# First gated-linear-unit slot loaded in the last state-space turn, and its first pair of products put ahead of the row tiles

## The diff under test

Slot 0 gets a tensor of its own (`wraw0`), allocated ahead of the state-space block, and a semaphore that both blocks know (`landed0`); SyncE issues its two transfers in the state-space block behind the last turn's transfers, and no longer at the start of the first-layer block. TensorE runs pair 0 first, then the adaLN rows, and the row tiles stand in groups of 3, 2, 2, 1 and 1 between half pairs, all of them in banks 6 and 7, each waiting for the copy of the tile before it. ScalarE's order follows: both cuts, sigmoid 0, then copies and sigmoids in turn, with the cut of slot 2 ahead of the last two copies. GpSimd waits for VectorE's low part of slot 0 ahead of its own first cut.

```diff
--- before.py
+++ after.py
@@ -589,6 +589,8 @@
                                  kb[:, :, (L - 1 - s) * GC:(L - 1 - s) * GC + P]).then_inc(tz_in, 16)
                 for n in range(1, ADA_PER):
                     load_ada(i * ADA_PER + ADAS + n)
+            for dst, src in glu_halves(a, m.wraw0[:], 0):
+                sp.dma_start(dst, src).then_inc(m.landed0, 16)
             sp.wait_ge(st_copied, 2)
             for half, re in ((0, "re"), (1, "im")):
                 cols = slice(half * NP, (half + 1) * NP)
@@ -854,11 +856,11 @@
 
 
 
-    def __init__(self, nc, c, name):
-        sb = lambda n, d=F32: c.enter_context(nc.sbuf_tensor(f"{name}_{n}", [P, 2, KT * WC], d))
-        self.raw, self.hi, self.lo = sb("wraw"), sb("whi", F32R), sb("wlo", F32R)
+    def __init__(self, nc, c, name, first, first_landed):
+        sb = lambda n, d=F32, s=(P, 2, KT * WC): c.enter_context(nc.sbuf_tensor(f"{name}_{n}", list(s), d))
+        self.raw, self.hi, self.lo = (first[:], sb("wraw1", F32, (P, KT * WC))[:]), sb("whi", F32R), sb("wlo", F32R)
         signal = c.enter_context(semaphores(nc))
-        self.landed = [signal(f"{name}_landed0"), signal(f"{name}_landed1")]
+        self.landed = [first_landed, signal(f"{name}_landed1")]
         self.hi_ready, self.lo_ready = signal(f"{name}_hi_ready"), signal(f"{name}_lo_ready")
 
     def load(self, sp, n, pieces, free=None, count=None):
@@ -879,13 +881,13 @@
         act.wait_ge(self.landed[slot % 2], self.landed_by(slot))
         if done is not None:
             act.wait_ge(done, count)
-        act.copy(self.hi[:, n % 2], self.raw[:, slot % 2]).then_inc(self.hi_ready, 1)
+        act.copy(self.hi[:, n % 2], self.raw[slot % 2]).then_inc(self.hi_ready, 1)
 
     def cut_lo(self, pool, n, slot=None):
 
         slot = n if slot is None else slot
         pool.wait_ge(self.hi_ready, n + 1)
-        pool.tensor_tensor(self.lo[:, n % 2], self.raw[:, slot % 2], self.hi[:, n % 2].bitcast(F32),
+        pool.tensor_tensor(self.lo[:, n % 2], self.raw[slot % 2], self.hi[:, n % 2].bitcast(F32),
                            ALU.subtract).then_inc(self.lo_ready, 1)
 
     def wait_landed(self, pe, slot):
@@ -921,9 +923,9 @@
                            ALU.mult, ALU.add).then_inc(free, 1)
 
 
-def glu_halves(a, st, t):
-
-    view = st.raw[:, t % 2].rearrange("p (h k n) -> p h k n", h=2, n=P)
+def glu_halves(a, raw, t):
+
+    view = raw.rearrange("p (h k n) -> p h k n", h=2, n=P)
     return [(view[:, h], w[0].rearrange("(k p) n -> p k n", p=P)[:, :, t * P:(t + 1) * P])
             for h, w in enumerate((a["ssm_w_glu_a"], a["ssm_w_glu_b"]))]
 
@@ -1088,8 +1090,6 @@
         tiles = [(m.xsum[0:ST, 0:D], a["x_sample"].rearrange("b t f -> (b t) f"), SEQ, ST)]
         tiles += [(xrows[:, t, :], a["x_prompt"][0, t * P:(t + 1) * P, :], t * P, P) for t in range(SEQ // P)]
         row_in = [S(f"row_in{t}") for t in range(len(tiles))]
-        BEFORE = 4
-        row_bank = lambda t: 2 + 2 * (t % 3) if t < BEFORE else 6
         tiles_for = [1 + -(-min(SEQ, (n + 1) * CH) // P) for n in range(NCH)]
         arows = m.tail[0:LATE, 0:NC2 * P].rearrange("r (b f) -> r b f", b=NC2)
         blk = c.enter_context(nc.Block())
@@ -1131,7 +1131,7 @@
         def pieces(n):
 
             if n < W1:
-                return glu_halves(a, st, n)
+                return glu_halves(a, st.raw[n % 2], n)
             if n < KV0:
                 e, j = divmod(n - W1, 4)
                 if j < 2:
@@ -1142,11 +1142,10 @@
                 what, s = order[n - KV0]
                 s += KS * (what == "v")
                 parts, src = KT, (wq if what == "q" else wk)[:, :, s * WC:(s + 1) * WC]
-            return [(st.raw[:, n % 2].rearrange("p (k n) -> p k n", k=parts), src)]
+            return [(st.raw[n % 2].rearrange("p (k n) -> p k n", k=parts), src)]
 
         @blk.sync
         def _(sp):
-            st.load(sp, 0, pieces(0))
             for t, (dst, src, _, _) in enumerate(tiles):
                 sp.dma_start(dst, src).then_inc(row_in[t], 16)
                 if t == 3:
@@ -1210,6 +1209,7 @@
                                        ALU.subtract).then_inc(hid_lo, 1)
 
             pool.memset(m.x[:, :, SEQ + ST:NT], 0.0).then_inc(pads, 1)
+            pool.wait_ge(st.lo_ready, 1)
             st.cut_lo(pool, 1)
             for t in range(KT - 2):
                 add_glu(t * NCH, (t + 1) * NCH)
@@ -1262,15 +1262,19 @@
                 for t in range(first, last):
                     _, _, start, n = tiles[t]
                     act.wait_ge(rows_turned, t + 1)
-                    act.mul(m.x[:, :, start:start + n], m.ps[:, row_bank(t):row_bank(t) + 2, :].rearrange("p u (k q) -> p (u k) q", q=P)[:, :, 0:n],
+                    act.mul(m.x[:, :, start:start + n], m.ps[:, 6:8, :].rearrange("p u (k q) -> p (u k) q", q=P)[:, :, 0:n],
                             ALPHA).then_inc(rows_copied, 1)
 
-            keep_rows(0, 2)
             st.cut_hi(act, 0)
-            keep_rows(2, 5)
             st.cut_hi(act, 1)
-            keep_rows(5, len(tiles))
-            for p in range(21):
+            sigmoid(0)
+            keep_rows(0, 3)
+            sigmoid(1)
+            keep_rows(3, 7)
+            sigmoid(2)
+            st.cut_hi(act, 2, pair_done, glu_end[0])
+            keep_rows(7, len(tiles))
+            for p in range(3, 21):
                 sigmoid(p)
                 if p + 1 in glu_end:
                     st.cut_hi(act, pairs[p][0] + 2, pair_done, p + 1)
@@ -1434,8 +1438,6 @@
                 st.wait_cut(pe, t)
                 if p >= 3:
                     pe.wait_ge(pair_out, p - 2)
-                elif p >= 1:
-                    pe.wait_ge(rows_copied, BEFORE)
                 hi, lo = halves(st.hi[:, t % 2]), halves(st.lo[:, t % 2])
                 for k in range(KT):
                     q = three_pass(pe, m.ps[:, 2 * (p % 3) + j, 0:CH], (hi[j][:, k], lo[j][:, k]),
@@ -1499,7 +1501,7 @@
                         pe.wait_ge(modulated, 1)
                     if what == "q":
                         st.wait_landed(pe, KV0 + n)
-                        w = st.raw[:, (KV0 + n) % 2].rearrange("p (k n) -> p k n", k=KT)
+                        w = st.raw[(KV0 + n) % 2].rearrange("p (k n) -> p k n", k=KT)
                     else:
                         st.wait_cut(pe, cut_of[n])
                         w = st.parts(cut_of[n], KT)
@@ -1527,27 +1529,32 @@
 
                 src, _, _, n = tiles[t]
                 pe.wait_ge(row_in[t], 16)
-                if t >= BEFORE - 1:
-                    pe.wait_ge(rows_copied, t if t >= BEFORE else t - 2)
-                b = row_bank(t)
+                if t >= 1:
+                    pe.wait_ge(rows_copied, t)
                 for k in range(KT):
-                    q = pe.transpose(m.ps[:, b + k // 4, (k % 4) * P:(k % 4) * P + n], src[:, k * P:(k + 1) * P], m.ident[0:n, 0:n])
+                    q = pe.transpose(m.ps[:, 6 + k // 4, (k % 4) * P:(k % 4) * P + n], src[:, k * P:(k + 1) * P], m.ident[0:n, 0:n])
                 q.then_inc(rows_turned, 1)
 
-            for t in range(BEFORE):
-                turn_row(t)
-            glu_half(0, 0)
-            pe.wait_ge(rows_copied, BEFORE)
+            def turn_rows(first, last):
+                for t in range(first, last):
+                    turn_row(t)
+
+            glu(0)
             pe.wait_ge(arows_in, 16 * NC2)
             for b in range(NC2):
                 q = pe.transpose(m.ps[:, 7, b * LATE:(b + 1) * LATE], arows[:, b, :], m.ident[0:LATE, 0:LATE])
             q.then_inc(arows_turned, 1)
-            glu_half(0, 1)
+            glu_half(1, 0)
             pe.wait_ge(mods_read, 1)
-            for t in range(BEFORE, len(tiles)):
-                turn_row(t)
-                p, j = divmod(t - BEFORE + 2, 2)
-                glu_half(p, j)
+            turn_rows(0, 3)
+            glu_half(1, 1)
+            turn_rows(3, 5)
+            glu_half(2, 0)
+            turn_rows(5, 7)
+            glu_half(2, 1)
+            turn_rows(7, 8)
+            glu_half(3, 0)
+            turn_rows(8, len(tiles))
             glu_half(3, 1)
             for p in range(4, 21):
                 glu(p)
@@ -2121,6 +2128,7 @@
         sb = lambda n, s, d=F32: c.enter_context(nc.sbuf_tensor(n, s, d))
         m = Mem()
         m.stored = c.enter_context(nc.semaphore("outputs_stored"))
+        m.landed0 = c.enter_context(nc.semaphore("first_landed0"))
         m.ps = c.enter_context(nc.psum_tensor("ps", [P, 8, 512], F32))
         m.ident, m.ones = sb("ident", [P, P]), sb("ones", [P, P])
         m.eps = sb("eps", [P, 1])
@@ -2144,8 +2152,9 @@
                         with nc.sbuf_tensor("wada", [P, 2 * NSL, KT, WC], F32, side="right") as m.wada:
                             params_block(nc, a, m)
                     m.hhi, m.hlo = (ch.enter_context(nc.sbuf_tensor(n, [P, KT, NT], F32R)) for n in ("hhi", "hlo"))
```

(3 more changed lines are left out.)

## The computation

```python
    y = y.reshape(nb, t, D_MODEL).astype(u.dtype)
    g = jax.nn.gelu(y)
    out = (g @ w_glu_a) * jax.nn.sigmoid(g @ w_glu_b)
...
        x = _layer_norm(ALPHA * x + (1.0 + gate_m) * out, p['ln_g'][layer, 0], p['ln_b'][layer, 0])
        h = x * (1.0 + scale_f) + shift_f
        hid = jnp.square(jax.nn.relu(h @ p['mlp_w1'][layer]))
```

## Baseline

| what | value |
|---|---|
| median of 3 runs | 1914.75 us |
| profiled execution: its own time | 1920.29 us |
| its span on the slowest core (core 1) | 1918.3 us |
| spans of the 8 cores | 1896.9 to 1918.3 us |
| mean granted TensorE clock, by core | 0.948 to 0.956 |
| busy share of the span: PE / PEld | 91% / 81% |
| busy share: DVE / ACT / POOL | 37% / 21% / 31% |
| HBM traffic over the span | 91 GB/s |

### Profiler output for the unedited kernel

One profiled execution on the slowest core, in us unless ns is written; L12 is line 12 of the kernel. 1 busy time (PEld: TensorE's weight loads), 2 busy tenths in 40 slices (PEclk: granted clock), 3 DMA queues, 4 the chain that ended last, 5 costly groups with the idle time before them and its releaser, 6 DMA issues. The chain is left out here.

```text
span 1918.3 us, 26605 instructions; the slowest of 8 cores (1896.9 to 1918.3 us)
## 1 busy us (share of the span) xinstructions
PE 1736.7 (91%) x11377; PEld 1559.5 (81%) x11377; DVE 718.6 (37%) x1326; ACT 402.1 (21%) x608; POOL 600.6 (31%) x593
## 2 busy tenths in 40 slices
PE   5669898886999999999999999999989999487997
PEld 1536555555999889999999999999989999357997
DVE  7556566751211545141323232222274111382202
ACT  1112322222211451213021212122142000051000
POOL 2066665540233333424242323233531010320000
PEclk9679999997999999999999999999999999788998
DMA  9075676746111002111112111111111121535990
GB/s 236 7 209 161 180 192 193 187 112 174 42 53 45 23 23 67 44 45 45 45 45 66 45 44 45 44 45 44 45 44 31 32 82 45 137 89 172 270 323 15
DMA packets 168232, 179.60 MB, mean 94 GB/s; under 512 B 11553, under 2 KB 151393, under 8 KB 168116
## 3 DMA queue, kind: packets, MB, share of 16 engines
q1 hardware_dynamic: 165380, 170.47, 30.6%
q0 software_dynamic: 2384, 7.21, 1.5%
q10 hardware_dynamic: 352, 0.23, 0.0%
HBM read 171.84 MB, written 1.84 MB: 91 GB/s over the span
## 5 line engine op out<-in xcount | busy, mean ns | idle before, releaser
L903 PE MATMUL ps<-hhi,first_whi 128*128 128x344 f32 x1344 | 436.2, 325 | 9.9 <-DVE pair L1326 3.6
L905 PE MATMUL ps<-hlo,first_whi 128*128 128x344 f32 x1344 | 432.2, 322 | 0.0
L904 PE MATMUL ps<-hhi,first_wlo 128*128 128x344 f32 x1344 | 432.1, 322 | 0.0
L888 POOL TENSOR_TENSOR first_wlo<-first_wraw,first_whi 128x2048 fp32r<-128x2048 f32 x47 | 216.9, 4614 | 431.4 <-ACT first_whi L882 431.4
L903 PEld LDWEIGHTS ps<-hhi,first_whi 128*128 128x128 f32 x1344 | 255.4, 190 | 12.1 <-issue 8.7
L904 PEld LDWEIGHTS ps<-hhi,first_wlo 128*128 128x128 f32 x1344 | 255.2, 190 | 0.9 <-issue 0.2
L905 PEld LDWEIGHTS ps<-hlo,first_whi 128*128 128x128 f32 x1344 | 255.2, 190 | 0.0
L903 PE MATMUL ps<-kk,first_whi 128*128 128x344 f32 x768 | 247.1, 322 | 1.7 <-POOL first_wlo L888 1.1
L905 PE MATMUL ps<-kk,first_whi 128*128 128x344 f32 x768 | 245.5, 320 | 0.0
L904 PE MATMUL ps<-kk,first_wlo 128*128 128x344 f32 x768 | 244.3, 318 | 0.0
L882 ACT CAST first_whi<-first_wraw 128x2048 fp32r<-128x2048 f32 x48 | 91.5, 1905 | 413.8 <-PE ps L905 322.9
(11 more groups left out here) (415 smaller groups left out, 2325.4 us busy)
## 6 DMA issues: line engine op xcount, KB each, us to landing
wada<-w_ada_in SPq DMA_DIRECT2D x48, 1024.0 KB, 7.5
first_wraw<-mlp_w_in SPq DMA_DIRECT2D x32, 1024.0 KB, 5.4
e_raw<-mlp_w_in SPq DMA_DIRECT2D x32, 1024.0 KB, 19.4
wada<-w_ada_kv_in SPq DMA_DIRECT2D x8, 1024.0 KB, 5.6
first_wraw<-w_kv_in SPq DMA_DIRECT2D x8, 1024.0 KB, 6.5
xnat<-x_prompt_in SPq DMA_DIRECT2D x8, 512.0 KB, 5.7
tz<-low SPq DMA_DIRECT2D x64, 64.0 KB, 2.8
first_wraw<-ssm_w_glu_a_in SPq DMA_DIRECT2D x8, 512.0 KB, 4.2
```

Source lines behind the costliest of these rows:

```text
L888: pool.tensor_tensor(self.lo[:, n % 2], self.raw[:, slot % 2], self.hi[:, n % 2].bitcast(F32), ALU.subtract).then_inc(self.lo_ready, 1)
L903: pe.matmul(out, lhs[0], rhs[0], start=first, stop=False)
L904: pe.matmul(out, lhs[1], rhs[0], start=False, stop=False)
L905: return pe.matmul(out, lhs[0], rhs[1], start=False, stop=last)
```

## On the chip

New time over old: 0.996, so close to no change.

| | before | after |
|---|---|---|
| device time, median | 1916.4 us (8 runs) | 1909.47 us (8 runs) |
| ratio to before | 1 | 0.996, 95% interval 0.9949 to 0.9972 |
| profiled execution: slowest core | 1918.3 us | 1906.3 us |
| spans of the eight cores, mean | 1908.9 us | 1902.8 us |

The ratio is a gain of about 7.7 us (5.4 to 9.8 us of 1916.4).

The account below looks back on a forecast made before the run. TensorE (91% busy) was taken as the bound. Start 446.1, work 37.3, sample and adaLN rows 1.0, bank waits 4 and clock 3 end pair 3 at 491.4, 9.4 us earlier; 9 kept, so 1906 us, range 1899 to 1914.

Parts of the forecast that it names:

- its larger chance (0.53): Whole kernel's time: within 0.5% of before had chance 0.53, faster by over 0.5% had 0.42, slower 0.05.
- The first product comes when the two cuts are done: Start of the first-layer block: slot 0 already there, cuts of 1.89 and 2.29 us, first product at about 446.1.
- The wait of pair 3 goes: TensorE ahead of pair 3: held up for the first gate because ScalarE's first sigmoid follows the last row copy; no separate size.
- Waits for the single pair of PSUM banks, about 4 us: Rows 2, 4 and 6 each wait for the preceding row's copy, 1.02 us and a handover; about 4 us in all.
- Half clock, about 3 us, once: TensorE's start from idle: granted clock lowered as after the earlier 3.60 us idleness, about 3 us lost, counted once.
- The sum, 9.4 us: End of pair 3: 446.1 + 37.3 + 1.0 + 4 + 3 = 491.4 instead of 500.8, 9.4 us earlier.
- Nearly all of it reaches the end: Behind pair 3 TensorE is the limit, so nearly all the gain should reach the kernel's end; 9 us kept.
- The way to no gain: Clock falls again after each of three waiting groups of rows, about 3 us each; gain gone, 1915 us.

## Looking back

### Why the prediction was right

The prediction was 1906 us with a range of 1899 to 1914 us, and its larger chance (0.53) stood on a change within 0.5%; 1909.47 us was measured, at a ratio of 0.996 (0.9949 to 0.9972).

**The main cause.** The change removes idle time of TensorE at two places between the state-space turns and the GLU's fourth pair: ahead of the first product, and ahead of pair 3, which waited 3.60 us for the first gate and on seven of eight cores ran at half clock behind that wait. Ahead of the first product the kernel before waited 10 to 12 us for its first row tile, whose transfer stood behind that of the first weight slot, and then 1.2 to 2.9 us for that slot's low part; the change waits there for the slot alone, 8.2 to 8.5 us. By themselves the early load took 3.9 us and the early sigmoid 5.3 us off the stretch from the turn's end to the sigmoid of pair 3 (62.43 us before). With both, and the first slot cut first, but the rows left where they were, it was 49.59 us. The change reached 55.19 us, because its new order of row tiles, with all of them in one pair of banks, gives 5.6 us back. What remains, 7.2 us, agrees with the measured 7.7 us (5.4 to 9.8).

**The first product comes when the two cuts are done: held.** The prediction had cuts of 1.89 and 2.29 us right at the block's start, so 8.7 us from the turn's end to the first product; it was 8.95 us on the mean of the cores (20.55 before). What held TensorE up before was more than the slot, which alone was named: its longest wait, 10 to 12 us, was for the first row's transfer behind that of the slot, and with only the load moved it was 5.8 to 7.6 us. With the load put back at the block's start, in the new order, TensorE waited 14.0 us on one core and the stretch was 61.04 us, so the order needs the early load.

**The wait of pair 3 goes: held, and it was worth about as much as the early load.** The prediction told of it in one sentence and gave it no price of its own. With the sigmoids of the change put back behind the row copies the 3.60 us wait returned on all eight cores and the stretch was 60.56 us, 5.4 us longer; with the load put back it was 5.9 us longer. Put into the kernel before alone, the early sigmoid, one moved line, brought 5.3 us and the early load 3.9 us.

**Waits for the single pair of PSUM banks, about 4 us: right.** Each row tile that directly follows a prompt row waited 1.21 us for the copy of the one before (1.02 us of copy and the handover), the one behind the short sample row 0.38 us. TensorE's waits after the first product sum to 4.4 us on the mean. 0.4 us of that were not foreseen: on three cores it waited 0.72 to 1.27 us for VectorE, which stood still behind a subtraction of GpSimd. With that subtraction held back no core waited there, and the stretch was 54.38 us.

**Half clock, about 3 us, once: nearly right in size.** Pair 0 took 9.5 us on the slowest core, about 2 us more than the 7.54 us of a pair at full clock. Behind the first group of rows the clock fell a second time on four of eight cores; on the slowest one the last row of the group took 1.85 us instead of 1.06 and the half pair behind it 4.76 us instead of 3.77. Of the 46.24 us from first product to sigmoid, the 38.3 us of work at full clock and 4.4 us of waits leave 3.6 us for half clock and handovers.

**The sum, 9.4 us, was too large by 2.2 us.** It took its "before" from the slowest core alone: 63.4 us from turn to sigmoid there, 62.43 us on the mean, which is 1.0 us. The other 1.2 us are the small misses above (0.3 us at the start, 0.4 in the waits, 0.6 in the clock and handovers). From slowest core to slowest core the stretch fell from 63.4 to 56.3 us, 7.1 us, and there the miss lies in the same three terms (0.4, 0.7 and 1.2 us).

**Nearly all of it reaches the end: held, as far as the runs show.** The MLP and the projections behind the stretch took 692.3 and 225.1 us before and 692.3 and 225.3 us after. Attention and the last layer took 1.7 and 0.6 us longer, in one execution of each kernel, where single cores of before differ by up to 10 us in attention; the 7.7 us of the whole runs shows no such loss.

**The way to no gain: partly seen.** The strongest way that the prediction named to a time that isn't faster was half clock behind each of three groups of rows; it came behind one group, on half the cores. What the prediction didn't see is that the row order costs more than it brings: it counted its waits as the price of an early first product, and didn't price the other way, to transpose the first four rows while their weights are being cut. With the rows put back into their old places and banks TensorE transposed them in that time, the first product came at 14.46 instead of 8.95 us, and yet pair 3 ended 5.6 us earlier. From the first product on it took 35.13 instead of 46.24 us, since four row turns (an estimate: 3.5 us), 4.4 us of waits and most of the 3.6 us of half clock and handovers were no longer between the products, against a start 5.5 us later.

### What to carry to other kernels

Price a reordering part by part, and against the neighbouring orders too, not only against the kernel before: here one moved sigmoid, an early load and an early cut of the slot brought 12.8 us together with the old row order, about 3.6 us more than load and sigmoid alone add up to, and the new row order gave 5.6 us of it back. Look at what stands ahead of the first consumer in an in-order engine's queue: a 0.46 us sigmoid behind nine row copies held TensorE up for 3.60 us and cost 5.3 us. And don't move work out of a stretch that is idle anyway: the early row transposes cost little there and, where no idle time followed them, also brought the clock up for the products.

### What the runs showed of the hardware

VectorE stood still while GpSimd subtracted. Four steps on 128x16 and wider f32 slices in SBUF, 0.43 us when alone, spanned 3.06 to 4.45 us on the four cores where GpSimd's subtraction on 128x2048 had begun ahead of them, and ended within 0.4 us of its end; with the subtraction behind them they took 0.43 us on all eight. The Trainium skill, "Advanced Engine Details and Errata", section "VectorE Performance Modes", says that the second SBUF port of VectorE is shared with GpSimd, so that GpSimd's instructions and VectorE's two-port ones block each other. The traces agree as far as the waiting goes (which mode VectorE's steps ran in, they don't show), and show that it lasted for what was left of the 4.6 us.

The clock at the start of the products depended on what TensorE had done just before. After 8.38 us of idleness the products of the change ran at half speed for some 4 us on the slowest core (0.287 us from one to the next, then 0.157), and for 3.3 to 6.2 us on the eight. With four row tiles transposed ahead of the products and no idle time between them, on core 0 of the kernel with the rows put back, the windows read 0.50 for the transposes, 0.92 where the products began and 1.00 behind. Transposes ahead of the products were not enough by themselves: with the early load alone four row tiles were transposed first too and the clock read 1.00, but TensorE then stood idle for 1.8 to 2.6 us before its first product, and on all eight cores the clock fell again there (0.50 on core 1, from 450.0 to 453.3 us).
